# First two steps of the out product fetched and split beside heads of the attention's last group

### What is the reference?

```python
def nsa_mixer(x, w_in, cmp_pe, cmp_w1, cmp_w2, w_out):
    ...
    o = (gates[..., 0:1] * o_cmp + gates[..., 1:2] * o_slc + gates[..., 2:3] * o_win).astype(x.dtype)
    return o.reshape(B, T, NSA_HEADS * DH) @ w_out

def reference(x, ...):
    for i in range(DEPTH):
        g = norm_gains[i]
        h = rmsnorm(x, g[0])
        m = nsa_mixer(h, ...) if i % N_MIXERS == 0 else sg_mixer(h, ...)
        x = x + rmsnorm(m, g[1])
        h = rmsnorm(x, g[2])
        x = x + rmsnorm(conv_ffn(h, ...), g[3])
    return x
```

### Which lines change?

The parts of the out product (`Down` with its semaphores and buffers) are built ahead of the attention stage, and their semaphores are kept over the barrier between the stages. Within the attention, at query tile 5 of the last group, the DMA queue fetches the weights of steps 0 and 1, after it has waited until the last group's queries are split. ScalarE and GpSimd split the weights and the first pieces of `oT` behind heads 36 and 42 of the last group's 64 (`OUT_AT`), and VectorE the low part of `oT` one head later. The queries and keys of the attention lie in the memory of these buffers: the raw weights at 92 to 100 KB are over the queries of group 3, the first slots at 68 to 84 KB over those of groups 0 and 1, their pieces of `oT` over low keys of groups 1 and 2; the slot order is turned from (0, 1, 2, 3) to (1, 2, 3, 0) for that. The out stage then starts at step 2 (`begun=AHEAD`) on all engines but TensorE, which still does all steps.

```diff
@@ -11,7 +11,7 @@
 
 
 
-from contextlib import ExitStack
+from contextlib import ExitStack, contextmanager
 
 import concourse.bass as bass
 from concourse import mybir
@@ -71,6 +71,13 @@
 
         self.in_stage.append(self.nc.alloc_semaphore(name=name))
         return self.in_stage[-1]
+
+    @contextmanager
+    def kept_for_next(self):
+
+        kept, self.in_stage = self.in_stage, []
+        yield
+        self.in_stage = kept + self.in_stage
 
     def end_stage(self):
         self.nc.clear_and_free_semaphores(self.in_stage)
@@ -1406,7 +1413,7 @@
 
 
 def out_memory():
-    return Memory(slots=[(60 + 8 * s, 64 + 8 * s, 116 + 4 * s, 118 + 4 * s) for s in range(4)] + [slot_at(132)], raw_w=92, raw_p=None,
+    return Memory(slots=[(60 + 8 * s, 64 + 8 * s, 116 + 4 * s, 118 + 4 * s) for s in (1, 2, 3, 0)] + [slot_at(132)], raw_w=92, raw_p=None,
                   x=146, y=158, gains=174, plain=182, sums=190, p_late=[100 + 4 * f for f in range(4)], shrinks=True)
 
 
@@ -1418,10 +1425,10 @@
 AHEAD = 2
 
 
-def to_ffn_stage(nc, chip, ctx, first_up, first_down, up, down):
+def to_ffn_stage(nc, chip, ctx, first_up, first_down, up, down, begun=0):
 
     block = ctx.enter_context(nc.Block())
-    ahead = AHEAD if first_up is not None else 0
+    ahead = AHEAD if first_up is not None else begun
 
     @block.sync
     def _(sp):
@@ -1477,11 +1484,14 @@
     return up, Down(nc, chip, f"{tag}_down", KF, w_down, p_in=p_store, p_stored=up.p_stored, memory=ffn_down_memory(), **down)
 
 
-def out_ffn_stage(nc, chip, ctx, oT, w_out, seven, norm, ffn):
+def out_down(nc, chip, oT, w_out, seven, norm):
+    return Down(nc, chip, "out", KD, w_out, p_here=oT, seven=seven, memory=out_memory(), **norm)
+
+
+def out_ffn_stage(nc, chip, ctx, first, seven, ffn):
     up, down = ffn_parts(nc, chip, "ffn0", seven, **ffn)
-    first = Down(nc, chip, "out", KD, w_out, p_here=oT, seven=seven, memory=out_memory(),
-                 coming=[(up.raw[:], up.source(0))], coming_after=KD + 4, came=up.raw_loaded, **norm)
-    to_ffn_stage(nc, chip, ctx, None, first, up, down)
+    first.coming, first.coming_after, first.came, first.own = [(up.raw[:], up.source(0))], KD + 4, up.raw_loaded, False
+    to_ffn_stage(nc, chip, ctx, None, first, up, down, begun=AHEAD)
 
 
 def gmlp_ffn_stage(nc, chip, ctx, w_down, seven, gmlp, norm, ffn):
@@ -2135,7 +2145,8 @@
     return jobs, tiles
 
 
-def nsa_attention_stage(nc, chip, ctx, nsa, p_cmp_in, oT):
+def nsa_attention_stage(nc, chip, ctx, nsa, p_cmp_in, oT, out):
+
 
     sem = lambda n: chip.semaphore(f"att_{n}")
     jobs, tiles = attention_plan()
@@ -2146,6 +2157,7 @@
     PARTS = ((0, 2), (2, 4), (4, NT))
     need = {J: g * len(PARTS) + p for g in range(GROUPS) for p, (first, _) in enumerate(PARTS) for J in (2 * (NT * g + first),)}
     LAG = 2
+    OUT_AT = {(GROUPS - 1) * PER_GROUP + 36 + 6 * j: j for j in range(AHEAD)}
     q_hi, q_lo, k_hi, k_lo, v_hi, v_lo = (sem(n) for n in ("q_hi", "q_lo", "k_hi", "k_lo", "v_hi", "v_lo"))
 
     scored, maxed, expd, inverted, scaled = (sem(n) for n in ("scored", "maxed", "expd", "inverted", "scaled"))
@@ -2248,6 +2260,11 @@
             g, i = divmod(Q, NT)
             if Q >= 2:
                 sp.wait_ge(turned, tiles[2 * (Q - 2)][-1][0] + 1)
+            if (g, i) == (GROUPS - 1, 5):
+                sp.wait_ge(q_lo, 2 * len(PARTS) * GROUPS)
+                sp.wait_ge(q_choice, 4 * GROUPS)
+                for j in range(AHEAD):
+                    out.load(sp, j)
             sp.dma_start(pc[Q % 2][:, :, 0:NCMP], p_cmp_in[i * P:(i + 1) * P, g * HPG:(g + 1) * HPG, 0:NCMP]
                          ).then_inc(pc_loaded[Q % 2], 16)
 
@@ -2322,6 +2339,8 @@
                                  bias=negmax[:, m % 8:m % 8 + 1], accum_out=den[:, m % 8:m % 8 + 1]).then_inc(expd, 1)
             if m in beside_head:
                 beside_head[m]()
+            if m in OUT_AT:
+                out.stream_hi(act, OUT_AT[m])
 
         def tile(J, n, key):
             rows = P if key is not None else NCMP
@@ -2380,6 +2399,8 @@
                                         ALU.mult, ALU.mult).then_inc(scaled, 1)
                 if m in beside_head:
                     low_k(*beside_head[m])
+                if m in OUT_AT:
+                    out.stream_w_lo(pool, OUT_AT[m])
                 if m in constants:
                     pool.wait_ge(scaled, m + 1)
                     make, done, count = constants[m]
@@ -2421,6 +2442,8 @@
             nc.vector.reciprocal(inv[:, m % 8:m % 8 + 1], den[:, m % 8:m % 8 + 1]).then_inc(inverted, 1)
             if m in beside_head:
                 beside_head[m]()
+            if m - 1 in OUT_AT:
+                out.stream_p_lo(dve, OUT_AT[m - 1])
 
         def largest(J, h):
             _, branch, i = jobs[J]
@@ -2549,9 +2572,12 @@
 
         stage(first_norm_stage, dict(tag="norm0", x_in=a["x"], pre_gain=gain(0, 0)), a["nsa_w_fm"])
         stage(nsa_projection_stage, nsa, a["nsa_w_fm"], a["nsa_w_tok"], a["cmp_pe"], a["cmp_w1"], a["cmp_w2"], p_cmp)
-        stage(nsa_attention_stage, nsa, p_cmp, oT)
-        stage(out_ffn_stage, oT, a["nsa_w_out"], Seven(chip),
-              norm=dict(x_in=a["x"], x_out=x_mid[0], post_gain=gain(0, 1), pre_gain=gain(0, 2)),
+        seven = Seven(chip)
+        out_product = out_down(nc, chip, oT, a["nsa_w_out"], seven,
+                               dict(x_in=a["x"], x_out=x_mid[0], post_gain=gain(0, 1), pre_gain=gain(0, 2)))
+        with chip.kept_for_next():
+            stage(nsa_attention_stage, nsa, p_cmp, oT, out_product)
+        stage(out_ffn_stage, out_product, seven,
               ffn=dict(w_up=a["ffn_w_up"][0], w_down=a["ffn_w_down"][0], conv=a["ffn_conv"][0], p_store=gated,
                        down=dict(x_in=x_mid[0], x_out=x_mid[1], post_gain=gain(0, 3), pre_gain=gain(1, 0),
                                  coming=gmlp_v_coming(chip, a["sg_w_v"]), coming_after=KF)))
```

### Where does the old version spend its time?

How to read it: one execution, slowest core, us unless ns; L and a number is a source line. 1 busy time by engine, 2 the same in 40 slices (tenths; PEclk the granted TensorE clock), 3 DMA queues, 4 the chain that set the end, 5 groups by cost and what they waited for, 6 DMA issues and landing times. The chain is left out here.

```text
span 3010.7 us, 36001 instructions
## 1 busy us (share of the span) xinstructions
PE 2803.0 (93%) x13398; PEld 2274.9 (76%) x13398; DVE 1521.8 (51%) x1877; ACT 1374.1 (46%) x2131; POOL 1281.7 (43%) x780
## 2 busy tenths in 40 slices
PE   7999698989889899999999799999998999998998
PEld 5898476766657688888778587788777788887887
DVE  2005688888866555554555311222566445555554
ACT  3223678787755544444343323211354444443332
POOL 1303544343434566664534222111433766663543
PEclk9999799999999999999999899999999999999999
DMA  3101100000024222222545211433643222223553
GB/s 143 42 29 42 30 8 10 8 10 8 10 79 140 84 84 84 84 84 77 199 143 186 88 55 70 155 126 112 218 161 124 77 84 84 85 84 123 174 181 123
DMA packets 122954, 279.39 MB, mean 93 GB/s; under 512 B 41954, under 2 KB 58658, under 8 KB 115746
## 3 DMA queue, kind: packets, MB, share of 16 engines
q1 hardware_dynamic: 122788, 277.18, 27.3%
HBM read 216.39 MB, written 60.75 MB: 92 GB/s over the span
## 5 line engine op out<-in xcount | busy, mean ns | idle before, releaser
L663 POOL TENSOR_TENSOR ffn_down_w_lo<-ffn_down_raw_w,ffn_down_w_hi 128x1024 fp32r<-128x1024 f32 x88 | 214.4, 2442 | 293.9 <-ACT ffn_down_w_hi L530 293.9
L1189 PE MATMUL banks<-seven,up_z_hi 128*128 128x512 f32 x1056 | 326.7, 390 | 10.4 <-ACT up_h_v L997 8.4
L702 DVE TENSOR_TENSOR ffn_down_p_lo<-ffn_down_raw_p,ffn_down_p_hi 128x512 fp32r<-128x512 f32 x88 | 209.2, 2386 | 194.3 <-ACT ffn_down_p_hi L535 194.2
L2437 DVE TENSOR_TENSOR att_pT_lo<-banks,att_pT_hi 128x512 fp32r<-128x512 f32 (+1 forms) x296 | 201.2, 688 | 77.6 <-ACT att_pT_hi L2330 52.6
L1189 PEld LDWEIGHTS banks<-seven,up_z_hi 128*128 128x128 f32 x1056 | 197.3, 188 | 55.8 <-ACT up_h_v L997 12.7
L1189 PE MATMUL banks<-seven,up_x_hi 128*128 128x512 f32 x704 | 222.9, 398 | 13.4 <-DVE seven L737 10.6
L829 PE MATMUL banks<-ffn_down_w_hi,ffn_down_p_hi 128*128 128x512 f32 x704 | 219.4, 393 | 14.3 <-DVE ffn_down_p_lo L702 10.7
L829 PE MATMUL banks<-ffn_down_w_lo,ffn_down_p_hi 128*128 128x512 f32 x704 | 218.0, 391 | 0.0
L829 PE MATMUL banks<-ffn_down_w_hi,ffn_down_p_lo 128*128 128x512 f32 x704 | 217.7, 391 | 0.0
L2330 ACT ACTIVATE att_pT_hi<-banks 128x512 fp32r<-128x512 f32 (+1 forms) x296 | 175.3, 596 | 92.6 <-PE banks L2520 90.1
L1189 PE MATMUL banks<-seven,up_y_hi 128*128 128x512 f32 x704 | 216.9, 389 | 0.6 <-DVE seven L758 0.6
(11 more groups left out here) (336 smaller groups left out, 6919.2 us busy)
## 6 DMA issues: line engine op xcount, KB each, us to landing
up_raw<-in_ffn_w_up SPq DMA_DIRECT2D x44, 1024.0 KB, 4.8
ffn_down_raw_w<-in_ffn_w_down SPq DMA_DIRECT2D x88, 512.0 KB, 3.7
gated<-up_cg SPq DMA_DIRECT2D x44, 512.0 KB, 2.6
ffn_down_raw_p<-gated SPq DMA_DIRECT2D x88, 256.0 KB, 3.8
sg_down_raw_w<-in_sg_w_out SPq DMA_DIRECT2D x32, 512.0 KB, 3.7
out_raw_w<-in_nsa_w_out SPq DMA_DIRECT2D x16, 512.0 KB, 3.6
ffn_down_x<-x_mid SPq DMA_DIRECT2D x16, 512.0 KB, 4.5
v_raw<-in_sg_w_v SPq DMA_DIRECT2D x16, 512.0 KB, 3.6
```

The lines of the kernel that those rows point to most:

```text
L663: self.nc.gpsimd.tensor_tensor(self.w_lo[s][:], self.raw_w[j % 2][:], self.w_hi[s][:].bitcast(F32), ALU.subtract).then_inc(self.w_lo_done, 1)
L702: self.nc.vector.tensor_tensor(lo[:], self.p_raw(j), hi[:].bitcast(F32), ALU.subtract).then_inc(self.p_lo_done, 1)
L1189: last = nc.tensor.matmul(self.bank(n, bank), a[:, k, :], self.seven.factor(product, part, k), start=(first and k == 0 and x == 0), stop=( ...
L2437: nc.vector.tensor_tensor(pT_lo[n % 2][0:rows, :], banks[0:rows, 4 + n % 2, :], pT_hi[n % 3][0:rows, :].bitcast(F32), ALU.subtract).then_i ...
```

### What were the times without the change?

| | |
|---|---|
| time, median of 3 runs | 3013.62 us (3003.64 to 3014.18) |
| time of the profiled execution | 3012.42 us |
| its span in the trace | 3010.7 us |
| TensorE (PE) busy | 2803.0 us, 93% |
| VectorE (DVE) busy | 1521.8 us, 51% |
| ScalarE (ACT) busy | 1374.1 us, 46% |
| GpSimd (POOL) busy | 1281.7 us, 43% |

### What was expected?

TensorE was taken to bound the kernel on both sides of the barrier, but not at it. Minus 10 plus 3.5 gave about 6.5 us less: 3007 us, range 2997 to 3014 us.

### Did it help?

The edit hardly moved the run time (-0.23%).

| | before | after |
|---|---|---|
| median time | 3010.88 us (8 runs) | 3003.80 us (8 runs) |
| lowest to highest | 3003.64 to 3014.18 us | 3000.74 to 3006.99 us |
| profiled execution | 3012.42 us | 3004.18 us |
| its span | 3010.7 us | 3002.4 us |

The ratio after to before is 0.9977, with a 95% interval of 0.9967 to 0.9987. The medians are 7.1 us apart; 0.13% and 0.33% of 3010.88 us make an interval of 3.9 to 9.9 us. (The kernel before was timed five times more beside the new one, so its median differs a little from that of the three runs above.) The change makes the kernel faster, by less than the 0.5% that the prediction counted as a move.

The account below looks back on a forecast made before the run.

Parts of the forecast that it names:

- The removed wait, 8.4 us: At the out product's start: with two steps ready, TensorE starts at about 878.1 us instead of 886.47, removing 8.4 us.
- Half a microsecond between the first two steps: In the out product: about half a microsecond of TensorE's waiting between its first two steps goes away.
- A gap of 2.5 us may keep the clock up, worth 1 us: At the boundary before the out product: a 2.5 us gap may keep TensorE's higher clock level, counted as 1 us.
- Steps 2 and 3 are fetched and split in time: In the out stage: two ready steps give TensorE about 11 us of work, covering fetch and split, without renewed waiting.
- The attention loses 3 to 4 us: In the attention: the moved split work costs 1.5 us a step, 3 to 4 us in all.
- The rest only shifts: Behind the out product's first steps: the rest of the program should only shift; no size given.

### Why was the prediction right, and where it was not?

The outcome, 7.1 us less by the medians (3.9 to 9.9), has one main cause: TensorE's wait at the start of the out product. It was idle for 10.91 us from the last attention matmul to the first out matmul and is now idle for 2.58 us, 8.33 us less. This wait was a chain of fetch and split behind the barrier. With the fetch alone moved into the attention it was 6.47 us and the kernel took 3007.98 us, 4.2 less than before (0.6 to 8.1 by the interval); with the slot order and the semaphores changed but nothing moved it was 10.59 us and the kernel took 3012.46 us, as before (3012.21).

- *The removed wait, 8.4 us.* Right: 8.33 us. TensorE did not start at 878.1 us, as was said, but at 880.36, since the attention ended 2.2 us later; 0.4 us of that was there before the first split.
- *Half a microsecond between the first two steps.* Mis-sized: the wait is gone, but it was worth some 0.2 us. In the kernel before it reads

```profile
888.34 1.05 PE L829 MATMUL banks<-out_w_hi,out_p_lo 128*128 128x512 f32 x2
...
889.24 0.50 PEld L829 LDWEIGHTS banks<-out_w_hi,out_p_hi 128*128 128x128 f32 x2 [0.57 <-DVE out_p_lo L702]
889.24 1.22 PE L829 MATMUL banks<-out_w_hi,out_p_hi 128*128 128x512 f32 x2
...
890.26 0.81 PE L829 MATMUL banks<-out_w_lo,out_p_hi 128*128 128x512 f32 x2
```

The 0.57 us are idle time of TensorE's weight load (PEld), which runs beside the matmuls; the matmul row shows no idle time. The pairs start 0.90 and 1.02 us apart here instead of the 0.85 us of the pair ahead, 0.22 us in all.

- *A gap of 2.5 us may keep the clock up, worth 1 us.* Wrong, and this is a step that failed. The clock fell all the same; in the kernel after, only later than before. (The ground that was given, a first pair of 1.22 us where one matmul took 0.40, compares two matmuls with one: at the full clock a pair's row is 0.62 us long, at 891.36 us in the kernel before.) The first fence has two stretches of the kernel before, from its first out matmul on, the second three of the kernel after (start and end in us; busy us of each engine; the granted clock is the third number from the end):

```profile
886.00:889.00 3.00, 2.53 (x6) 1.82 (x6) 3.00 (x2) 0.00 (x0) 2.63 (x1) 0.50 1.02 419
889.00:892.00 3.00, 3.00 (x10) 2.28 (x10) 0.18 (x1) 0.05 (x1) 0.00 (x0) 0.73 1.01 385
```

```profile
870.00:880.00 10.00, 7.25 (x38) 4.29 (x36) 5.54 (x9) 4.18 (x7) 0.00 (x0) 1.00 0.00 1
880.00:883.00 3.00, 2.64 (x9) 2.17 (x10) 0.00 (x0) 0.00 (x0) 0.00 (x0) 0.79 0.54 122
883.00:886.00 3.00, 3.00 (x10) 2.37 (x10) 0.00 (x0) 0.42 (x1) 0.00 (x0) 0.65 1.03 385
```

Before, the granted clock is 0.50, the lower level of 1.2 GHz, when the first out matmul starts, and 0.73 over 889 to 892 us; pairs of matmuls start 0.85 to 1.02 us apart up to 890.3 us, and 0.46 from 890.9 us on. After, the clock is full to 880 us, then 0.79 and 0.65, and pairs start 0.78 to 0.85 us apart from 881.9 to 885.2 us. So both ran about as long at half pace, 3.8 us before and 3.3 after. From the first out matmul to TensorE's next idle moment after the first steps (936.41 us before, 929.84 after) it took 49.94 us before and 49.48 after; of the 0.46 us between them 0.22 are the weight load's wait, so the clock gave at most some 0.2 us in this pair of traces. With VectorE's low parts made four heads after GpSimd's work instead of one the gap was the same 2.58 us, and the clock was at 0.50 over 880 to 883 us; there the first seven pairs, 6.1 us, were at half pace, longer than before the change. A gap of this length did not keep the clock up in either kernel. The Trainium skill, "TensorE: Matmul & The Clock Gate", section "What's actually happening", says that the number of matmuls at the lower level varies from run to run of one kernel. Each kernel was traced once here, so the traces can't show that; two kernels with the same gap of 2.58 us were back at full pace 4.9 and 6.1 us after their first out matmul, which fits it.
- *Steps 2 and 3 are fetched and split in time.* Right: ScalarE starts on step 2 at 885.58 us and TensorE has no idle row until 931.17 us, at the second half, where it waits 1.33 us, as it did before.
- *The attention loses 3 to 4 us.* Mis-sized: 1.8 us (from VectorE's repeated addition, 91.63 against 89.81 us; 1.81 again with the work done in the attention and then thrown away, a kernel that took 3015.02 us, 2.8 over the kernel before). The prediction gave each of the two steps 1.5 us, which makes 3 and was written as 3 to 4: it took a low part on VectorE as up to 2.6 us, from two that took 5.19 us together at the start of the out product, and let half arrive at TensorE. But those two ran beside GpSimd's subtractions. In the same trace the instruction takes 2.47 us when it starts 0.48 us after such a subtraction, and 0.68 us with none beside it:

```profile
907.18 2.40 POOL L663 TENSOR_TENSOR out_w_lo<-out_raw_w,out_w_hi 128x1024 fp32r<-128x1024 f32 x1 [1.58 <-ACT out_w_hi L530]
...
907.66 2.47 DVE L702 TENSOR_TENSOR out_p_lo<-oT,out_p_hi 128x512 fp32r<-128x512 f32 x1 [1.51 <-ACT out_p_hi L535]
...
937.00 0.68 DVE L702 TENSOR_TENSOR out_p_lo<-oT,out_p_hi 128x512 fp32r<-128x512 f32 x1
```

In the attention the long form came at one step alone: the first cost 1.86 us, with a low part of 2.44 us, the second 0.27 us, with one of 0.88 us, as VectorE reached it when GpSimd was nearly done. With VectorE's low parts made four heads after that subtraction instead of one they took 0.66 and 0.67 us and the attention lost 0.44 us. So the added work as such is nearly absorbed, at a busy share of 85% on VectorE (10.19 of 12 us); what cost was VectorE held for 2.44 us in one piece, behind which TensorE waited 1.66 us for the attention's own low part. (That run moved the low part and made it shorter at once; how much is due to either was not separated. Its median, 3003.84 us, is that of the change, so the saving shows in the trace alone.)
- *The rest only shifts.* Nearly: from the first out matmul to the end of the span it is 2122.0 us after and 2124.2 before. Some 0.5 us of that lies within the first 50 us of the product, as told above. The rest is not traced to a cause, and whether it belongs to the change is open: the kernel with the later low parts, which also had two steps ready, took 2123.0 us, and the three that split the first steps in the out stage took 2124.9, 2125.3 and 2126.5 us, with one execution traced of each.

The sum was forecast at -6.5 us and measured at -7.1. That they are near each other is in part luck, as the errors have opposite signs: the clock and the second wait gave some 0.5 us of the 1.5 counted, and the attention cost 1.7 us less than counted. The two traced executions differ by 8.3 us of span: 8.33 us less of waiting and 2.2 us less behind the first out matmul, against 1.82 us more in the attention and 0.40 us ahead of it.

### What carries over to other kernels?

A stage that begins with fetch and split behind a barrier costs the busy engine the chain each time it isn't prepared, here 8.3 of 10.9 us; look for the idle time in front of the first instruction of each stage, which a share of 93% busy hides, and prepare the first steps in memory that the stage before has finished with. More than half of this gain (4.2 of 7.1 us by the medians, 4.4 of 8.3 us of the wait in the traces) came from moving the DMA alone, which cost the attention nothing and needed memory for the raw tiles only. When the preparation shares a stage with other work, keep VectorE's instructions with two SBUF inputs away from long GpSimd ones: moving the two low parts by three heads took 1.4 us of 1.8 off the cost in the trace, too little to show in the medians. A length read beside another engine's work isn't the instruction's own: look for the same instruction by itself before it is counted.

### What did the runs show of the hardware?

- VectorE's 128x512 subtraction with both inputs in SBUF took 0.66 us by itself and 2.44 us when it started 0.49 us after the start of a GpSimd subtraction of 2.38 us: it ended 0.55 us after that one, as if it had waited for GpSimd's end. The second time it ended 0.54 us after it. The out product of the kernel before has the same: 0.68 us by itself, 2.47 us when started 0.48 us after a subtraction of 2.40 us, ending 0.55 us after it. The Trainium skill, "SBUF — State Buffer", section "Who interferes with whom", says that a VectorE instruction with two SBUF inputs contends with a GpSimd instruction that reads SBUF and that the one that issues first keeps the shared ports for its whole length. The traces agree that VectorE is held until GpSimd ends. By the rule it would end its own 0.66 us after that; the traces have 0.54 and 0.55 us.
- TensorE's clock fell to 1.2 GHz around a pause of 2.58 us. In the kernel after it was granted in full to 880 us and fell only once TensorE was at work again (restart at 880.36 us; pairs start 0.47 to 0.53 us apart up to 881.9 us, then 0.85); in the kernel with the later low part it had fallen by the restart at 879.51 us (0.50 over 880 to 883 us, first pairs 0.99 and 0.85 us apart). Shortening the pause from 10.91 us did not spare the matmuls the slow pace.
- From the last attention matmul through the addition into `oT`, the barrier and the stage's start to the first matmul it takes 2.58 us; that is what is left of the gap, the same in both kernels that had two steps ready.
